# The two expert outputs of each token tile added by GpSimd instead of VectorE

## The diff under test

At the end of each expert stage GpSimd waits for the two loaded choices of a tile and adds the second onto the first, in place. VectorE waits for this sum instead of the load, and adds it to the tokens: one addition of 128x1024 elements where it had two. The order of VectorE's additions stays.

```diff
@@ -658,6 +658,10 @@
                         if p == NP - 1:
                             gather(lay, b, u, p + 2)
                     reached("y_ready", b + NP)
+                for t in range(NT):
+                    pool.wait_ge(S(f"tile_moved{t}"), 16 * (lay + 2))
+                    back = YB[lay][t]
+                    nc.gpsimd.tensor_tensor(back[:, 0, :], back[:, 0, :], back[:, 1, :], ALU.add).then_inc(S("back_summed"), 1)
                 return n
@@ -2014,9 +2018,8 @@
                 def add_back(t):
 
-                    dve.wait_ge(S(f"tile_moved{t}"), 16 * (lay + 2))
-                    for c in range(2):
-                        tt(X[:, t, :], X[:, t, :], YB[lay][t][:, c, :], ALU.add)
+                    dve.wait_ge(S("back_summed"), NT * lay + t + 1)
+                    tt(X[:, t, :], X[:, t, :], YB[lay][t][:, 0, :], ALU.add)
```

## What the kernel has to compute

```python
for l in range(DEPTH):
    # layer 0: attention and retention; layer 1: gated convolution; each added to xp, xs
    ...
    xp = xp + hier_moe(rms_norm(xp, norm_ffn[l]), ...)
    xs = xs + hier_moe(rms_norm(xs, norm_ffn[l]), ...)

def hier_moe(h, w_grp, b_grp, w_rexp, b_rexp, w_gate, w_up, w_down):
    ...                      # gates: zero but for the two chosen experts of a token
    for g in range(N_GROUPS):
        a = jnp.einsum('nd,edf->nef', x, w_gate[g])
        u = jnp.einsum('nd,edf->nef', x, w_up[g])
        hid = jax.nn.silu(a) * u * gates[:, g, :, None]
        out = out + jnp.einsum('nef,efd->nd', hid, w_down[g]).astype(F32)
```

## The kernel as it stood

| | |
|---|---|
| time, median of 3 runs | 914.61 us (911.88 to 915.16) |
| span of the profiled execution | 914.2 us |
| TensorE matmul busy | 860.6 us (94%) |
| VectorE busy | 337.3 us (37%) |
| ScalarE busy | 214.0 us (23%) |
| GpSimd busy | 93.4 us (10%) |
| VectorE in the chain that ended last | 7% of the span |

### Its profile

The page is one execution under the profiler, slowest core; times in us unless marked ns, Lnnn a source line. Parts: engine busy times, 40 slices in busy tenths (PEclk is TensorE's granted clock), DMA queues, the critical chain, the costliest instruction groups (busy, mean ns, idle before and its releaser), DMA issues.

```text
span 914.2 us, 14127 instructions
## 1 busy us (share of the span) xinstructions
PE 860.6 (94%) x5406; PEld 495.1 (54%) x5406; DVE 337.3 (37%) x809; ACT 214.0 (23%) x464; POOL 93.4 (10%) x110
## 2 busy tenths in 40 slices
PE   8999999999999999899778999989999999989875
PEld 5888888888843333333235555447983333333222
DVE  1521653542541111112053689993162110121105
ACT  4322333522211111011122223236121111111110
POOL 1300000000011110111100000000001111111110
PEclk9999999999999999999997999999999999999998
DMA  9971830595979999999999521132559999999996
GB/s 355 416 280 55 210 121 4 183 420 201 390 285 418 411 419 419 417 418 418 419 409 421 228 94 48 46 121 113 210 207 377 414 408 419 419 417 417 417 419 250
DMA packets 49730, 276.91 MB, mean 303 GB/s; under 512 B 11304, under 2 KB 11456, under 8 KB 20920
## 3 DMA queue, kind: packets, MB, share of 16 engines
q1 hardware_dynamic: 35472, 244.94, 66.2%
q0 software_dynamic: 13616, 30.02, 9.4%
q10 hardware_dynamic: 576, 1.05, 0.3%
HBM read 267.62 MB, written 31.66 MB: 327 GB/s over the span
## 4 chain that ended last, share of the span: by engine, by line
PE 66%; DMA 11%; SPq 11%; DVE 7%; issue 3%; ACT 2%; DVEq 0%; ACTq 0%; POOLq 0%
PE PS L701 13%; PE PS L1132 12%; SPq L458 11%; PE PS L1255 9%; PE PS L1156 8%; PE PS L961 7%; DMA slot<-in_experts 7%; PE PS L938 2%; PE PS L1110 2%; DMA slot<-outs 2%; DVE X L1621 2%; DMA outs<-Y,IDX 2%; PE PS L1274 2%; PE PS L1067 1%; DVE YC L2096 1%
## 5 line engine op out<-in xcount | busy, mean ns | idle before, releaser
L1132 PE MATMUL PS<-slot,XG 128*64 128x512 f32 x1024 | 230.1, 596 | 14.2 <-DMA slot<-in_experts 13.9
L1132 PEld LDWEIGHTS PS<-slot,XG 128*64 128x64 f32 x1024 | 70.6, 137 | 152.9 <-issue 134.0
L1951 DVE SCALAR_TENSOR_TENSOR hid_by_token<-PS,SC,SG 128x256 f32<-128x256 f32 x32 | 15.5, 483 | 336.3 <-ACT SG L1516 336.3
L701 PE MATMUL PS<-slot,HT 128*128 128x256 f32 x576 | 131.2, 382 | 2.2 <-ACT HT L1356 2.2
L1156 PE MATMUL PS<-slot,HID 128*64 128x512 f32 x512 | 118.1, 604 | 7.0 <-ACT HID L1521 7.0
L701 PEld LDWEIGHTS PS<-slot,HT 128*128 128x128 f32 x576 | 107.1, 190 | 19.9 <-ACT HT L1356 4.0
L1255 PE MATMUL PS<-HC,slot 128*128 128x384 f32 x256 | 88.8, 503 | 1.6 <-DVE HC L2045 1.6
L1255 PEld LDWEIGHTS PS<-HC,slot 128*128 128x128 f32 x256 | 48.9, 195 | 41.6 <-issue 11.5
L1156 PEld LDWEIGHTS PS<-slot,HID 128*64 128x64 f32 x512 | 34.3, 139 | 65.5 <-issue 59.5
L1530 ACT ACTIVATE Y<-PS,SC 128x1024 f32<-128x1024 f32 x32 | 35.7, 1115 | 144.1 <-PE PS L1156 144.1
L619 POOL DMA_INDIRECT XGT<-rows,IDX x34 | 34.8, 1023 | 303.0 <-DVE SC L1944 248.3
(11 more groups left out here) (308 smaller groups left out, 824.5 us busy)
## 6 DMA issues: line engine op xcount, KB each, us to landing
slot<-in_experts SPq DMA_DIRECT2D x192, 1024.0 KB, 15.7
slot<-in_w_pw SPq DMA_DIRECT2D x12, 1024.0 KB, 10.5
slot<-in_w_in SPq DMA_DIRECT2D x11, 1024.0 KB, 12.0
outs<-slot POOLq DMA_DIRECT2D x12, 512.0 KB, 10.3
slot<-outs SPq DMA_DIRECT2D x6, 1024.0 KB, 8.7
slot<-in_w_out SPq DMA_DIRECT2D x4, 1024.0 KB, 7.5
rows<-X POOLq DMA_DIRECT2D x6, 512.0 KB, 8.8
KTC<-in_k_past POOLq DMA_DIRECT2D x1, 2048.0 KB, 14.0
```

Source lines behind the costliest of these rows:

```text
L701: last = mm(PS[:, in_bank(n), 0:UCOL], HT[:, k, P * t:P * (t + 1)], w[:, k, :], start=k == 0, stop=k == KD - 1)
L1132: last = mm(PS[CAP * e:CAP * (e + 1), 2 + p % 2, :], XG[:, p % 2, k, CAP * e:CAP * (e + 1)], w[:, k % 2, e, :], start=k == 0, stop=k == KD ...
```

## Measured

The kernel now needs 1.0% more time.

With the change the kernel takes 924.07 us (median of six, 921.26 to 925.2), before 914.88 us (median of six): 1.010 times as long, 95% interval 1.0083 to 1.0117, or 9.2 us more. The prediction was 922.5 us.

The account below looks back on a forecast made before the run. The prediction took VectorE's additions at both stage ends as the limit, with GpSimd's slower additions put in front. Between 2.6 us (free overlap) and 9.8 us (exclusion) it added 8 us, for 922.5 us, range 916.5 to 926.

Parts of the forecast that it names:

- VectorE sets both stage ends: Both stage ends: VectorE's nine additions, 1.24 us each almost without a gap, are the limit; output store and squares wait.
- GpSimd starts late: Both stage ends: GpSimd must wait for ScalarE's last Y, ending at 901.22 and 471.49, so starts about 901.35 and 471.6.
- An addition on GpSimd takes 2.4 us: GpSimd's additions at stage ends: two or three streams at the fill's 0.96 us, so 1.9 to 2.9, taken as 2.4.
- Exclusion, the likelier of two cases: Stage ends: additions of SBUF operands on GpSimd and VectorE exclude each other, perhaps not completely; if so, 4.9 us later each.
- free overlap: Stage ends, the other case: both engines' additions overlap freely; each stage ends 1.3 us later, 2.6 us in two.
- GpSimd's three additions run back to back, and VectorE begins after them: Last stage end under exclusion: GpSimd's next addition is already queued; VectorE begins at 908.55, needs 7.4 us, to 916.
- The sum: Whole kernel: the delay of both stage ends, taken as 8 us, giving 922.5 us; slower had chance 0.67.
- The 8 us added: Both stage ends together: the delay chosen for exclusion that is perhaps not complete.
- full exclusion: Both stage ends: SBUF additions of the two engines never overlap; 4.9 us later each, 9.8 in both, so 924.4.
- No slack downstream: After both stage ends: convolution stage and output store begin with the last sum, so nothing takes up the delay.

## Afterwards

### Why the prediction was right, with one step that went another way

The main cause: a GpSimd addition and a VectorE addition of two SBUF operands shut each other out. So at the end of each stage GpSimd's three additions of 2.33 us stood in one line with VectorE's six instead of beside them: 14.02 us, where VectorE alone had needed 11.4 for its nine. The first of the three stands ahead of VectorE's in any case, as VectorE's first addition needs its sum. This line also starts later: VectorE had begun 1.60 us before the end of ScalarE's last Y, GpSimd began 0.43 us behind it (1.57 and 0.35 at the end of layer 1). Together that is 4.64 and 4.55 us, the 9.2 us of the change. That the exclusion costs time without any wait for a sum is shown by a kernel in which VectorE did all of its work as early as before and GpSimd's sums went into buffers that nobody read: it took 8.7 us more than before.

- **VectorE sets both stage ends: right.** Before, its additions followed one another at 1.24 us up to the last sum, and ScalarE's squares and the output store waited for that one.
- **GpSimd starts late: right, and a little later than forecast.** The forecast let it begin 0.11 to 0.13 us after the end of ScalarE's last Y, the last signal that it waits for; it took 0.43 and 0.35 us (471.38 to 471.81, 901.96 to 902.31).
- **An addition on GpSimd takes 2.4 us: right.** An undisturbed one took 2.33 us (2.30 from start to start), 1.9 times the 1.224 of VectorE. The forecast was the middle of 1.9 to 2.9 us, two or three times GpSimd's fill of 0.96 us; that it fell so near is in part luck, as no run tests that way of counting. The Trainium skill (GPSIMD Engine Reference, "Performance versus the Vector engine") gives 4497 ns for an addition of 2048 fp32 elements, an estimate of 2.25 us for 1024; the trace agrees, with 2.33.
- **Exclusion, the likelier of two cases: right.** The forecast had 4.9 us a stage for it, and 1.3 for free overlap; the two stages lost 4.64 and 4.55. With VectorE's order turned round, so that its additions with a PSUM operand run while GpSimd adds, these kept 1.22 us and the kernel took only 1.6 us more than before. The Trainium skill (SBUF — State Buffer, "Who interferes with whom") states that a VectorE instruction with two SBUF inputs contends with a GpSimd one that reads SBUF; the runs agree: 3.2 to 3.4 us for such additions that met GpSimd's from their start on, 1.22 for those with one SBUF input. The Trainium skill (SBUF — State Buffer, "SBUF: two separate sides") states that the one that starts first has the shared ports for the whole instruction and the other fully blocks; the trace agrees: GpSimd's second addition began 0.06 us before VectorE's first and kept its 2.3 us.
- **GpSimd's three additions run back to back, and VectorE begins after them: wrong.** They ran in the order GpSimd, GpSimd, VectorE, GpSimd, VectorE. VectorE's first addition was issued at 474.17 just behind GpSimd's second (474.11), which ran its 2.3 us to 476.4; then VectorE had its 1.1 to 1.2 us up to 477.54, and GpSimd's third, issued at 476.41, took 3.32 us instead of 2.33. The total differs little: in either order the three GpSimd additions and VectorE's first two are one line, 3 x 2.33 + 2 x 1.24 = 9.5 us (as measured, 471.81 to 480.83 is 9.0), and the four others come behind it.
- **The sum: right in kind, with a discount that no run bears out.** The 8 us added were a cut from the 9.8 of full exclusion, for an exclusion that might not be complete. No run shows an incomplete one. The 9.2 us are full exclusion with smaller terms: GpSimd's additions followed each other by 2.30 us instead of 2.4 and VectorE's first two needed some 1.1 us each once GpSimd's had ended, instead of 1.24, against a start 0.2 to 0.3 us later.
- **No slack downstream: right.** With the change at the end of layer 0 alone the kernel took 5.4 us more, at the end of layer 1 alone 5.7 us more, with intervals of some 2 us on each; the stages themselves lost 4.6 us each.

That the two profiled spans lie only 5.3 us apart was no sign of slack. Of the 3.9 us that are missing there, 2.74 arose at the convolution's first matmuls, which ran at a granted clock of 0.50 up to between 490 and 494 us in the profiled execution before the change and at 1.00 in the one after: 13.40 against 10.66 us from the first of them to the same activation of ScalarE. The rest isn't followed up. The fastest executions of the two kernels, 911.88 and 921.26 us, are 9.4 us apart.

### What to carry to other kernels

Before work of VectorE is moved to GpSimd, look at where the operands of what VectorE does meanwhile lie: additions with a PSUM operand ran at full speed beside GpSimd (1.22 us), additions of two SBUF operands took 3.3 us, and the engines' times nearly added up (9.0 us for three on GpSimd and two on VectorE, 9.5 by sum). What is moved must then cost less on GpSimd than it saved on VectorE (here 2.33 us against 1.24), or VectorE needs other work for that time; the same additions in another order cost 1.6 us instead of 9.2. It must also be able to start as early: here the additions began 2.0 us later than before, as GpSimd first waited for the last Y. A record that grows from 1.22 to 3.3 us while its operands and size stay the same is a sign of such blocking: here VectorE's first one began at 474.17, though by the order of the ends it was held until GpSimd's addition ended near 476.4.

### What the runs showed of the hardware

In these runs the block goes both ways: at both stage ends VectorE's waiting addition got its turn ahead of GpSimd's next one, and that one then took 3.32 us instead of 2.33. The first GpSimd addition of the kernel took 2.33 us as the later undisturbed ones did, and began 0.43 us after the signal it waited for.
